# Attention steps in pairs, vectors loaded as rows, first projection blocks cast straight into SBUF, and output weights folded later

## What was changed

- `phase1_order` goes by rounds of two steps: two qk, then the two pv of the round before, with the up matmuls ahead of the first of them.
- The vectors are loaded as rows into one tile, transposed once on PE and copied out by DVE.
- The blocks of the conditioning matrices are issued on POOL's queue ahead of its other set-up, and the first six blocks of w_in are cast straight into the ring (22 blocks by cast in all). The casts to HBM of w_in, w_up and w_down are issued later.
- w_out is loaded after the first projections and folded for sequence 0 in round 0, for the other two in round 1 between the relus; ACT stores the result. SP loads the output blocks after the second pair of y stores, and in the last rounds ahead of them.

```diff
@@ -21,7 +21,7 @@
 ATT_SCALE = HD ** -0.5
 NCORES = 8
 GW = 512
-LOOK = 3
+CAST_BLOCKS = 22
 PAIR_FILL = 14
 OFF_FILL = 9
@@ -45,36 +45,35 @@
 def phase1_order(A, B):
+
     m = 256 if B is not None else 0
     trans = [("tn", b) for b in range(4)] if B is not None else []
     items, done = [], 0
     if A is not None:
-        n = len(A.steps)
+        rounds = len(A.steps) // 2
         even = max(0, m - 3 * PAIR_FILL - (4 * OFF_FILL if A.j0 else 0))
         spent = 0
-        for s in range(n + LOOK):
-            if s < n:
-                items.append(("qk", s))
-            b = s - LOOK
-            want = 0
-            if b >= 2:
+        for t in range(rounds + 1):
+            if t < rounds:
+                items += [("qk", 2 * t), ("qk", 2 * t + 1)]
+            if t in (1, 2):
+                items += trans[2 * t - 2:2 * t]
+            for b in (2 * t - 2, 2 * t - 1) if t > 0 else ():
                 hl, j = A.steps[b]
-                quota = (b - 1) * even // (n - 2)
-                want = quota - spent
-                spent = quota
-                if j == 0 and hl > 0:
-                    want += PAIR_FILL
-                if j == A.j0 and A.j0:
-                    want += OFF_FILL
-            elif b == -1:
-                items += trans[0:2]
-            for _ in range(min(want, m - done)):
-                items.append(("up", done))
-                done += 1
-            if b >= 0:
+                want = 0
+                if t > 2:
+                    if b % 2 == 0:
+                        quota = (t - 2) * even // (rounds - 2)
+                        want = quota - spent
+                        spent = quota
+                    if j == 0 and hl > 0:
+                        want += PAIR_FILL
+                    if j == A.j0 and A.j0:
+                        want += OFF_FILL
+                for _ in range(min(want, m - done)):
+                    items.append(("up", done))
+                    done += 1
                 items.append(("pv", b))
-            if b in (0, 1):
-                items += trans[2 + b:3 + b]
     else:
         items += trans
     while done < m:
@@ -105,6 +104,7 @@
             ntri += 4 * G.ntl
             nfac += 4 * (G.ntl - 1)
             noff += 4 if G.j0 else 0
+        self.use(("vc",))
         for v in range(16):
             self.block(("ada", v), ("ada", v))
             self.use(("ada", v))
...
+    maxtiles = max(S // 128, PT + 1, 33)
+    rawK = sbuf("rawK", [128, maxtiles * 256], F32)
+    rawV = sbuf("rawV", [128, maxtiles * 256], F32)
     kT = view(rawK, 0, [128, 4, maxtiles * 128], BF16)
     Vr = view(rawV, 0, [128, maxtiles, ATT], BF16)
-    wo32 = view(rawK, 0, [128, 8, D], F32)
     Ftok = sbuf("Ftok", [128, maxtiles, NH], F32)
     Eend = sbuf("Eend", [128, maxtiles + 1, NH], F32)
     kfac = sbuf("kfac", [128, maxtiles, NH], F32)
...
     cu = view(u1, 24576, [128, 4, GW + 2], F32)
     lfc = view(u1, 16384, [128, PT, NH], F32)
     xraw = sbuf("xraw", [128, 4 * D], F32)
-    wob = [view(rawV, 0, [128, 8, D], BF16), view(rawV, 16384, [128, 8, D], BF16), view(xraw, 0, [128, 8, D], BF16)]
+
+
+    seg = maxtiles * 256
+    wo32 = [view(rawV, 8192 + 4096 * c, [128, D], F32) for c in range(6)]
+    wo32 += [view(rawK, c * seg + 2048, [128, D], F32) for c in range(2)]
+    wsp = sbuf("wsp", [128, D], BF16)
+    wob = [[view(xraw, 2048 * c, [128, D], BF16) for c in range(8)],
+           [view(rawK, c * seg + 6144, [128, D], BF16) for c in range(2)]
...
@@ -473,10 +487,10 @@
     def block_in(e, key):
         n = plan.block_of[key]
-        if n < 16:
+        if n < CAST_BLOCKS:
             e.wait_ge(d_wa[n % 3], 16 * (n // 3 + 1))
         else:
-            e.wait_ge(d_w[n % 3], 16 * ((n - 16) // 3 + 1))
+            e.wait_ge(d_w[n % 3], 16 * ((n - CAST_BLOCKS) // 3 + 1))
         return n % 3
@@ -603,6 +617,9 @@
             filled(ins, key)
         e.wait_ge(s_const, 1)
+        e.wait_ge(d_vrow, 16 * 6)
+        claim(e, ("vc",))
+        filled(e.transpose(bank(("vc",))[:, 0:68], vrow, identF[0:68, 0:68]), ("vc",))
         e.wait_ge(s_silu, 3)
         for v in range(16):
             s = block_in(e, ("ada", v))
@@ -754,8 +771,12 @@
                 e.activation(hT[:, c, 0:G.W], bank(key).bitcast(BF16)[:, cc * 512:cc * 512 + G.W], AF.Identity,
                              bias=modc[:, G.si, sh, c:c + 1], scale=modc[:, G.si, sc, c:c + 1]).then_inc(s_h, 1)
-        e.dma_start(out=wo32, in_=w_out.rearrange("(c p) n -> p c n", p=128)).then_inc(d_wo, 16)
-        e.wait_ge(d_col, 16 * 13)
+        def wout_out(s_):
+            for c in range(8):
+                e.wait_ge(s_fold, 8 * s_ + c + 1)
+                e.dma_start(out=wout_b[s_, c * 128:(c + 1) * 128, :], in_=wob[s_][c]).then_inc(d_wob[s_], 16)
+
+        e.wait_ge(s_cT, 1)
         e.activation(ctmp[:, :, :], cT[:, :, :], AF.Exp, scale=-1.0).then_inc(s_ce, 1)
         e.wait_ge(s_eps, 1)
         for it in range(-1, NG + 1):
@@ -783,6 +804,9 @@
                     e.activation(rec[:, 0:W], bank(("L", it, hl))[:, 0:W], AF.Ln).then_inc(s_ll, 1)
                     e.wait_ge(s_ll, 4 * it + hl + 1)
                     e.activation(rec[:, 0:W], rec[:, 0:W], AF.Exp, scale=-1.0).then_inc(s_rec, 1)
+            if it == 1:
+                wout_out(1)
+                wout_out(2)
             if A is not None:
                 written(e, ("st", it))
                 TW = A.TW
@@ -816,9 +840,12 @@
                 if B is not None and p < B.ntl:
                     e.wait_ge(s_x2, 2 * ntl0[it - 1] + B.ntl + p + 1)
                     ssq(xres[0:B.TW, p, :], B, p, SSF, LNF, RSF, D, s_sqF, s_lnF, s_rsF)
+            if it == 0:
+                wout_out(0)
             if C is not None:
...
@@ -906,7 +933,17 @@
             written(e, ("up", B.idx, f))
             e.tensor_scalar(rbuf[:, m % 4, 0:B.W], bank(("up", B.idx, f))[:, 0:B.W], 0.0, None, ALU.max).then_inc(s_r, 1)
-        e.wait_ge(d_col, 16 * 13)
+        def wout_scaled(s_, c):
+
+            if s_ == 2:
+                e.wait_ge(s_fold, 16 + c)
+            e.scalar_tensor_tensor(wob[s_][c], wo32[c], gcol[:, 2, c:c + 1], gt1b[s_], ALU.mult, ALU.mult).then_inc(s_fold, 1)
+
+        written(e, ("vc",))
+        e.tensor_copy(cT[:, :, :], bank(("vc",))[:, 36:68].rearrange("p (s c) -> p c s", c=8)).then_inc(s_cT, 1)
+        e.tensor_copy(gcol[:, :, :].rearrange("p a b -> p (a b)"), bank(("vc",))[:, 0:24])
+        e.tensor_copy(wcv[:, :, :], bank(("vc",))[:, 24:36].rearrange("p (j c) -> p c j", c=4)).then_inc(s_cols, 1)
+        e.wait_ge(d_col, 16 * 2)
         e.wait_ge(s_ce, 1)
         e.tensor_scalar(ctmp[:, :, :], ctmp[:, :, :], 1.0, None, ALU.add).then_inc(s_silu, 1)
         e.wait_ge(s_silu, 1)
@@ -936,13 +973,6 @@
         e.wait_ge(s_const, 1)
         first_modulated(groups[0])
-        e.wait_ge(d_gt1, 16 * 3)
-        e.wait_ge(d_wo, 16)
-        for s_ in range(3):
-            for c in range(8):
-                e.scalar_tensor_tensor(wob[s_][:, c, :], wo32[:, c, :], gcol[:, 2, c:c + 1], gt1b[s_], ALU.mult,
-                                       ALU.mult).then_inc(s_fold, 1)
-
         for it in range(-1, NG + 1):
             A, B, C = group(it), group(it - 1), group(it + 1)
             if it >= 0:
@@ -965,6 +995,8 @@
                             waiting = hl
                     elif s % 8 == 7:
                         relu(B, s // 8)
+                        if it == 1 and 6 <= s // 8 < 22:
+                            wout_scaled(1 + (s // 8 - 6) // 8, (s // 8 - 6) % 8)
                         if waiting is not None:
                             attended(A, waiting)
                             waiting = None
@@ -977,6 +1009,11 @@
             if C is not None and it >= 0:
                 first_norm(C, range(C.ntl))
                 first_modulated(C)
+            if it == 0:
+                e.wait_ge(d_gt1, 16 * 3)
+                e.wait_ge(d_wo, 16 * 8)
+                for c in range(8):
+                    wout_scaled(0, c)
             if B is not None:
                 down_out(B, 1)
             if C is not None:
...
@@ -1129,7 +1174,22 @@
             e.wait_ge(s_att, 4 * A.idx + hl + 1)
             e.tensor_tensor(sqa[:, hl, 0:A.W], mT[:, hl, 0:A.W], mT[:, hl, 0:A.W], ALU.mult).then_inc(s_sqa, 1)
+        def ada_block(v):
+            src = w_ada[:, v * 512:(v + 1) * 512] if v < 12 else w_adaf[:, (v - 12) * 512:(v - 11) * 512]
+            if v >= 3:
+                written(e, ("ada", v - 3))
+            e.dma_start(out=wring[:, v % 3, :, :], in_=src.rearrange("(c p) n -> p c n", p=128)).then_inc(d_wa[v % 3], 16)
+
+        def first_block(name):
+
+            n = plan.block_of[name, 0]
+            written(e, plan.blocks[n - 3][1])
+            e.dma_start(out=wring[:, n % 3, :, :], in_=w_in[:, in_col[name]:in_col[name] + 512].rearrange(
+                "(c p) n -> p c n", p=128)).then_inc(d_wa[n % 3], 16)
+
         e.memset(onesF[:, :], 1.0).then_inc(s_misc, 1)
```

(113 more changed lines are left out.)

## What the kernel has to compute

```python
def run_layer(x, c, ...):
    sh1, sc1, gt1, sh2, sc2, gt2 = jnp.split(jax.nn.silu(c) @ w_ada + b_ada, 6, axis=-1)
    h = modulate(rmsnorm(x, g1), sh1, sc1)
    q, k, v, logf, bg, u = mix_inputs(h, w_in, b_f)      # u is cg * u
    att = attend(q, k, v, logf)      # causal softmax(q k / 8 + F_q - F_k) v, F = cumsum(logf)
    cv, conv_state = short_conv(u, conv_prev, w_conv)
    merged = jnp.concatenate([rmsnorm(att, g_att), rmsnorm(bg * cv, g_conv)], axis=-1)
    x = x + gt1[:, None, :] * (merged @ w_out)
    h = modulate(rmsnorm(x, g2), sh2, sc2)
    x = x + gt2[:, None, :] * (jnp.square(jax.nn.relu(h @ w_up)) @ w_down)
    return x, k, v, logf, conv_state
# the outputs: modulate(rmsnorm(x, g_final), silu(c) @ w_adaf + b_adaf), and k, v, logf, conv_state
```

## Where the time went without the edit

| | |
|---|---|
| Time, median of 3 runs | 4698.0 us |
| Profiled execution: its own time, and span of its slowest core | 4699.55 us, 4698.0 us |
| Busy of the span: PE, DVE, ACT, POOL | 88%, 33%, 37%, 39% |
| Stretch 0 to 231 us: PE busy | 1.29 + 54.50 + 4.64 us |
| Stretch 231 to 438 us: PE busy, DMA share | 57.60 us, 1.01 |
| Stretch 438 to 530 us: PE busy, DMA share | 62.19 us, 0.43 |
| PE's wait for the silu (DVE sT L915) | 48.7 us, once |
| ACT's exp in attention, 128x1024 | 1.02 us each |
| First fold products (DVE, L943) | 13 in 14.51 us |
| Last two loads wring<-win_b ahead of group 0's attention | 49.98 and 44.49 us |

### Its profile

The page is one execution under the profiler, slowest core; times in us unless marked ns, Lnnn a source line. Parts: engine busy times, 40 slices in busy tenths (PEclk is TensorE's granted clock), DMA queues, the critical chain, the costliest instruction groups (busy, mean ns, idle before and its releaser), DMA issues.

```text
span 4698.0 us, 74638 instructions; the slowest of 8 cores (4657.9 to 4698.0 us)
## 1 busy us (share of the span) xinstructions
PE 4113.5 (88%) x23204; PEld 1636.2 (35%) x23204; DVE 1554.0 (33%) x2571; ACT 1757.6 (37%) x2723; POOL 1840.1 (39%) x2660
## 2 busy tenths in 40 slices
PE   2206899999999999999679789999999999999978
PEld 0102343434333242433334344343433334243233
DVE  0302435242424242232332442534342424223232
ACT  0002324343544536456021232434353453635610
POOL 1102244353443525345144434444344452533524
PEclk8557899999999999999869799999999999999989
DMA  9997544444435261441754754444443526144143
GB/s 161 137 138 119 163 146 153 153 144 137 142 101 169 64 215 46 140 122 57 185 130 129 245 185 153 153 148 140 147 133 117 162 73 197 48 143 116 55 135 126
DMA packets 556194, 637.09 MB, mean 136 GB/s; under 512 B 42120, under 2 KB 494728, under 8 KB 555820
## 3 DMA queue, kind: packets, MB, share of 16 engines
q1 hardware_dynamic: 488656, 550.16, 38.8%
q0 software_dynamic: 38384, 44.06, 7.8%
q10 hardware_dynamic: 28784, 38.09, 2.4%
HBM read 602.37 MB, written 97.01 MB: 149 GB/s over the span
## 4 chain that ended last, share of the span: by engine, by line
PE 75%; DMA 10%; ACT 4%; SPq 3%; issue 3%; DVE 2%; POOL 2%; POOLq 0%; ACTq 0%; DVEq 0%
PE ps L503 73%; DMA wring<-win_b 4%; DMA wring<-wout_b 3%; SPq L1251 2%; PE ps L585 1%; ACT h0r L741 1%; DMA wring<-w_ada 1%; POOL xraw L1202 1%; SPq L1239 1%; DMA wring<-w_adaf 1%; DMA wring<-wdn_b 1%; POOL xraw L1107 1%; ACT qT L815 1%; DMA tmpr<-modd 1%; ACT hT L754 0%
## 5 line engine op out<-in xcount | busy, mean ns | idle before, releaser
L503 PE MATMUL ps<-hT,wring 128*128 128x512 bf16 (+1 forms) x6528 | 1596.5, 374 | 275.8 <-DMA wring<-win_b 226.9
L776 ACT ACTIVATE xpr<-ps 128x1024 bf16<-128x1024 f32 (+4 forms) x1284 | 1119.5, 875 | 866.1 <-PE ps L503 863.3
L503 PE MATMUL ps<-wring,u 128*128 128x512 bf16 x4160 | 915.8, 382 | 13.7 <-DMA wring<-wdn_b 13.3
L503 PEld LDWEIGHTS ps<-hT,wring 128*128 128x128 bf16 x6528 | 540.0, 99 | 1011.0 <-issue 555.4
L907 DVE TENSOR_SCALAR tmpr<-ps 128x512 bf16<-128x512 f32 (+1 forms) x544 | 358.0, 659 | 1305.1 <-PE ps L503 1301.6
L1185 POOL TENSOR_TENSOR u<-tmpr 128x512 bf16<-128x512 bf16 (+1 forms) x544 | 556.2, 1024 | 444.1 <-DVE tmpr L907 428.7
L1115 POOL TENSOR_TENSOR Vs<-rawV,kfac 128x128 bf16<-128x128 bf16 x1284 | 520.5, 414 | 411.8 <-PE ps L503 410.8
L503 PEld LDWEIGHTS ps<-wring,u 128*128 128x128 bf16 x4160 | 404.7, 98 | 503.9 <-issue 28.7
L503 PE MATMUL ps<-xpr,Vs 128*64 128x512 bf16 (+4 forms) x2568 | 482.2, 372 | 14.1 <-POOL xpr L1126 6.4
L1107 POOL TENSOR_TENSOR xraw<-xraw,tmpr 128x512 f32<-128x512 f32 x130 | 162.7, 1282 | 837.5 <-DVE tmpr L859 837.3
L503 PE MATMUL ps<-qT,rawK 64*128 64x512 bf16 (+4 forms) x2568 | 457.9, 354 | 26.3 <-DVE mTr L1095 13.6
(11 more groups left out here) (109 smaller groups left out, 2585.1 us busy)
## 6 DMA issues: line engine op xcount, KB each, us to landing
wring<-wup_b SPq DMA_DIRECT2D x136, 1024.0 KB, 5.5
wring<-wdn_b SPq DMA_DIRECT2D x136, 1024.0 KB, 5.6
wring<-win_b SPq DMA_DIRECT2D x102, 1024.0 KB, 7.4
wring<-wout_b SPq DMA_DIRECT2D x34, 1024.0 KB, 13.3
xpr<-xp SPq DMA_DIRECT2D x64, 512.0 KB, 5.9
xpr<-xp SPq DMA_DIRECT2D x128, 256.0 KB, 6.4
yp<-xraw SPq DMA_DIRECT2D x64, 512.0 KB, 4.7
kp<-u ACTq DMA_DIRECT2D x64, 256.0 KB, 6.8
```

What stands on the lines that cost most here:

```text
L503: return e.matmul(out, lhsT=lhsT, rhs=rhs, start=start, stop=stop, skip_group_check=True)
L776: e.activation(Pr[0:TWk, a % 4, :, c0:W], psum[0:TWk, b:b + 2, c0:W], AF.Exp, scale=ATT_SCALE).then_inc(s_P, 1)
```

## Expected

It took TensorE's order to bound the kernel from group 1 on, and full DMA engines with waits for w_in and silu before that. 4698 - 150 (pairing) - 165 (start) - 20 (end) = 4363 us; predicted 4365, range 4280 to 4480 us.

## On the chip

Faster: a run takes 3.7% less time than it did.

The changed kernel took 4515.84, 4518.59 and 4524.72 us, against 4692.55 to 4698.0 us before: the ratio is 0.9625, 95% interval 0.9603 to 0.9647, some 176 us less. The profiled run of 4515.84 us has its slowest core at 4514.3 us, which is 183.7 us under the 4698.0 us of the core profiled before. The medians of all runs contain runs in which one die had a lower clock; the ratio leaves those out, and so does this text.

A forecast was written before the change was run, and what follows sets the result against it.

The forecast's parts named there:

- pairing attention steps: Attention on TensorE: two steps together pay three shape changes once, up to 0.3 us in each of 642 pairs; 150 us taken.
- the start: Before attention: silu some 30 us earlier, five projections freed from waiting, group 0's attention near 200 us; about 165 us off.
- the end: Last round: output blocks loaded earlier, where TensorE waited 26.8 us for one; about 20 us.
- The term of 0.23 us a pair: Attention: saving taken per pair of steps, against up to 0.3 us from shape changes; 150 us in all.
- The next step: After group 0's attention starts: DMA full until about 440 us, first down projection needs w_down; 165 us off, not 240.
- the fold, moved into VectorE's later work: Later VectorE work: 24 added products of about 1.1 us, with room for them at 33% busy.
- the way to a worse time: Attention stalls lose 150 us and block loads beside casts eat the start: near 4670 us; no separate chance given.

## Looking back

### Why the prediction of the size was wrong, and of the direction right

The forecast was 4365 us as the sum of three savings: 150 us from pairing attention steps, 165 us at the start, 20 us at the end. The kernel is faster, but by some 176 us, to about 4520 us, which is above the range of 4280 to 4480 us. Pairing gave 115 us or so, the start 54 us and the end 12 us: of the 155 us that are missing, about 35 belong to pairing, 111 to the start and 8 to the end.

**The main cause of the gain** is the pair order. With that order alone in the kernel before, it took 4583 us against 4698 us (ratio 0.9753, interval 0.9731 to 0.9776): 115 us. With everything but that order it took 4621 and 4632 us (ratio 0.9848, interval 0.9819 to 0.9876): 71 us.

**The main cause of the shortfall** is the start: POOL's casts of w_up and w_down, which the change leaves as they were, slow the block loads that now run beside them.

**Pairing: the mechanism was right, the size too high.** It was said that each change of matmul shape costs TensorE about 0.1 us, three per step, and that two steps together pay them once. With half of the exp taken away a pair of steps falls from 2.565 to 2.253 us, and TensorE hardly waits for the exp in either (from 2050 us to the end of round 7 not at all before, 0.6 us in the same round with half the exp), so the three changes are 0.312 us. The Trainium skill says in "TensorEngine Tiling (Array Packing)", key properties, that changing the tiling mode drains TensorE; the trace agrees, at some 0.10 us a change. The term of 0.23 us a pair, 150 us in all, measured 115 / 642 = 0.18 us. In the long stretches of a head it was 0.21 to 0.23 us (2.565 to 2.36 us with 32 key blocks, 2.65 to 2.42 us with 28), as forecast. What was left out are the joints between heads: from the last step of one head to the fifth of the next, round 7 needs 9.28, 9.28 and 9.28 us before and 9.49, 10.17 and 9.27 us after, so pairing saves nothing there. TensorE's waits for the relu rose from 13.0 to 44.1 us in the whole run, for the exp from 12.9 to 28.3 us. Groups 0 and 9, the shortest, even took 4.3 and 4.2 us longer in attention.

**The start: the step that failed.** It was forecast that attention of group 0 would start near 200 us, and it did (185.9 us against 439.2): the silu came at 13.4 us instead of 48.3, and the wait of 187.3 us for a block of w_in is gone. The next step was wrong: that the DMA engines would be free at about 440 us as before, that the arrival of w_down for the first down projection would set the limit, and that 165 us would remain. The arrival of w_down set nothing: its last cast landed at 487.2 us, and the first load from it was issued at 555.8 us. Two other things were missed.
- Between group 0's attention and group 1's stand six blocks of w_in and two of w_out, read by SP beside POOL's casts of w_up and w_down. The blocks of w_in took 32.0 to 109.0 us to land, median 70.2, and TensorE waited 118.9 us for them; group 1's attention started 78.5 us earlier than before and not 250. With those two casts left out, the up and down blocks read from the copy of w_in in their place, and SP's order of loads unchanged, the median was 9.9 us, group 1's attention began at 343.2 us instead of 476.6, and the kernel took 4373.0 us. That puts 143 to 152 us of lost gain on the casts.
- The change adds traffic. Casting six blocks straight into the ring repeats a cast whose copy in HBM is still needed, and w_out is now loaded through POOL's queue: that queue carries 54.55 MB in the run instead of 44.06. The last cast lands at 487.2 us instead of 444.0, and the engines are full until about 475 us instead of 440. What this part alone costs was not tried.

A further 24 us were lost until round 2, on the profiled core; by the medians of the eight cores it was 12 us. Part of it is that core: its granted clock was 0.80 in round 1, with up-projection matmuls about 0.265 us apart against 0.22 in other rounds, and the round took 101.4 us; on core 5 of the same run, at a clock of 0.98, it took 91.8 us, against 89.8 us before. The stretch behind the round took 132.6 us at a clock of 0.94, against 119.8 us at 1.00 before. The forecast also put the fold, moved into VectorE's later work, at nothing. In round 1 VectorE is busy 61.0 us instead of 38.8, a fold product takes 1.28 us and not 1.1, and with everything but the pair order the round took 95.3 us; whether the fold causes that was not tried.

The forecast had named slow block loads beside the casts as the way to a worse time, at 45 to 50 us each, but put none of it into the sum. The trace of the kernel before already showed six blocks of w_in taking 28.4 to 118.0 us beside the same casts, and eight such loads had to come.

**The end**: 20 us were forecast for the earlier load of the output blocks. The wait of 26.8 us is gone, and the stretch behind the last attention is 12.1 us shorter; in its place TensorE waits 11.4 us there for VectorE to finish a row of the residual sum.

### What to carry to other kernels

When a chain is moved earlier while its transfers stay the same, write down the DMA traffic between each pair of milestones: the gain at the first milestone (253 us here) is worth only what the next one keeps (79 us, then 54). On TensorE, put matmuls of one tile shape side by side: each change of shape cost some 0.10 us here, as much as half a matmul of 512 columns, and the saving is real where the other engine in the loop (here the exp, 1.94 us of a 2.36 us pair) leaves slack. Measure both parts of such a change alone; here they add up (0.9753 x 0.9848 = 0.9605 against 0.9625).

### What was not expected of the hardware

- Two cores had a lower clock for a while, and not the other two of their die: from 477 to 578 us of the kernel after, cores 6 and 7 were granted 0.80 on average, and cores 4 and 5 of the same die 1.00 and 0.98 in the same stretch of their own spans. It is not a mean between the two levels of 1.2 and 2.4 GHz: on core 7 every window of 10 us from 490 to 600 us has 0.81, and from 620 us it is 1.00 again.

```profile
490.00:500.00 10.00, 10.00 (x52) 3.76 (x51) 2.30 (x4) 3.19 (x5) 6.00 (x9) 0.81 0.06 13
590.00:600.00 10.00, 10.00 (x39) 4.13 (x38) 0.00 (x0) 0.00 (x0) 0.00 (x0) 0.81 1.07 308
620.00:650.00 30.00, 30.00 (x195) 15.29 (x194) 9.85 (x20) 12.97 (x30) 4.95 (x4) 1.00 0.71 210
```

  Before the stretch, core 7's TensorE had been busy 83.8 of 260 us at a granted clock of 0.62. Cores 4 and 5 had been busy 79.1 of some 251 us at 0.64 ahead of theirs, so this does not tell them apart, and the cause stays open. Up matmuls on core 7 were then about 0.265 us apart, against 0.22 in other rounds, and the round took 101.4 us against 91.8 on core 5.
- A 1 MB block load by SP, which takes 9.9 us in the median when the casts of w_up and w_down are left out, needs 70.2 us beside POOL's casts of 4 MB each, although SP's queue gets a quarter of the engines' time.
